# The first token tile's norm behind both mixers, moved in among the second tile's output products

## What was changed

TensorE's transposes of tile 0 behind each mixer are called from inside `output_rows`, ahead of the last block (`k == 1`) of the last load of tile 1, so ahead of the last two products (six matmuls); those of tile 1 stay behind the projection. ScalarE forms the root of tile 0, rounds tile 0, then turns to tile 1. VectorE adds the residual of tile 0 and scales it, adds the residual of tile 1, then splits tile 0 and scales and splits tile 1. The work of each instruction is the same.

```diff
-            def output_rows(loads, start=False, first_done=None):
+            def output_rows(loads, start=False, first_done=None, inside=None):
...
                         for k in range(2):
+                            if inside and end and tt == TT - 1 and k == 1:
+                                inside()
                             for half in range(2):
                                 last = product(bank(2 * tt + half), lambda w: src(w, k, tt),
...
-                output_rows([rows(2), rows(3)], first_done=proj_out[m])
+                output_rows([rows(2), rows(3)], first_done=proj_out[m], inside=inside)
...
-            mixer_projection(0, HG_OUT, [(mixed_ready, tt + 1) for tt in range(TT)])
-
-
-            transposed_norm(1)
+            mixer_projection(0, HG_OUT, [(mixed_ready, tt + 1) for tt in range(TT)], lambda: transposed_norm(1, (0,)))
+            transposed_norm(1, (1,))
...
-            mixer_projection(1, AT_OUT, [(o_evac, GROUPS * UNITS)] * TT)
-
-
-            transposed_norm(3)
+            mixer_projection(1, AT_OUT, [(o_evac, GROUPS * UNITS)] * TT, lambda: transposed_norm(3, (0,)))
+            transposed_norm(3, (1,))
...
             hi_mixed(0, HG_OUT)
-            inverse_norm(1, [(h_ready[1], 2), (h_ready[1], 4)])
-            hi_norm(1)
+            for tt in range(TT):
+                inverse_norm(1, [(h_ready[1], 2), (h_ready[1], 4)], tiles=(tt,))
+                hi_norm(1, (tt,))
...
             hi_mixed(1, AT_OUT)
-            inverse_norm(3, [(h_ready[3], 2), (h_ready[3], 4)])
-            for x, (dst, src, tt, q, b) in enumerate(NORM_PARTS[3]):
-                act.wait_ge(hn_transposed[3], x + 1)
-                nc.scalar.copy(hT_router[:, 4 * q:4 * q + 4, tt * P:(tt + 1) * P],
-                               bank(b).rearrange("p (a b) -> p a b", a=4)).then_inc(hT_ready[3], 1)
+            for tt in range(TT):
+                inverse_norm(3, [(h_ready[3], 2), (h_ready[3], 4)], tiles=(tt,))
+                for q in range(2):
+                    act.wait_ge(hn_transposed[3], 2 * tt + q + 1)
+                    nc.scalar.copy(hT_router[:, 4 * q:4 * q + 4, tt * P:(tt + 1) * P],
+                                   bank(4 + 2 * tt + q).rearrange("p (a b) -> p a b", a=4)).then_inc(hT_ready[3], 1)
...
             mixer_output(0, 1, HG_OUT)
-            scale_norm(1, [(hn, 1, 1)])
-            lo_norm(1)
+            residual(1, proj_out[0], HG_OUT + 3, (0,))
+            scale_norm(1, [(hn, 1, 1)], (0,))
+            residual(1, proj_out[0], HG_OUT + 3, (1,))
+            lo_norm(1, (0,))
+            scale_norm(1, [(hn, 1, 1)], (1,))
+            lo_norm(1, (1,))
...
             mixer_output(1, 3, AT_OUT)
-            scale_norm(3, [(hn, 0, 3)])
+            for tt in range(TT):
+                residual(3, proj_out[1], AT_OUT + 3, (tt,))
+                scale_norm(3, [(hn, 0, 3)], (tt,))
```

More of the change, by code:

```diff
@@ L524, in _, with transposed_norm @@
             mm = nc.tensor.matmul
-            def transposed_norm(n):
+            def transposed_norm(n, tiles=(0, 1)):
                 for x, (dst, src, tt, q, b) in enumerate(NORM_PARTS[n]):
+                    if tt not in tiles:
+                        continue
                     pe.wait_ge(hn_ready[n], x + 1)
@@ L581, in output_rows, with mixer_projection @@
                             last.then_inc(first_done, 1)
-            def mixer_projection(m, first, mixed_is_ready):
+            def mixer_projection(m, first, mixed_is_ready, inside):
                 for tt in range(TT):
@@ L882, in _, with inverse_norm @@
             own = Chain(act, act_own)
-            def inverse_norm(n, inputs, own=own):
-                for tt in range(TT):
+            def inverse_norm(n, inputs, own=own, tiles=(0, 1)):
+                for tt in tiles:
                     act.wait_ge(*inputs[tt])
@@ L903, in hi, with hi_norm @@
                 nc.scalar.copy(split[:, SPLIT_OF[n], 0, :], raw_of(n)).then_inc(hi_ready, 1)
-            def hi_norm(n):
+            def hi_norm(n, tiles=(0, 1)):
                 for x, (dst, src, tt, q, b) in enumerate(NORM_PARTS[n]):
+                    if tt not in tiles:
+                        continue
                     act.wait_ge(hn_transposed[n], x + 1)
@@ L1132, in lo, with scale_norm @@
                                 ALU.subtract).then_inc(split_ready, 1)
-            def scale_norm(n, rows):
-                for tt in range(TT):
+            def scale_norm(n, rows, tiles=(0, 1)):
+                for tt in tiles:
                     dve.wait_ge(rstd_ready[n], tt + 1)
@@ L1143, in scale_norm, with lo_norm @@
                                                    in1=gain[:, row, c], op0=ALU.mult, op1=ALU.mult).then_inc(hn_ready[n], 1)
-            def lo_norm(n):
+            def lo_norm(n, tiles=(0, 1)):
                 for x, (dst, src, tt, q, b) in enumerate(NORM_PARTS[n]):
+                    if tt not in tiles:
+                        continue
                     dve.wait_ge(hT_hi[n], x + 1)
@@ L1162, in mixer_output, with residual @@
                 lo(first + 4)
-                residual(n, proj_out[m], first + 3)
-            def residual(n, first_done, last_load):
-                for j in range(4):
+            def residual(n, first_done, last_load, tiles=(0, 1)):
+                for j in range(2 * tiles[0], 2 * tiles[-1] + 2):
                     tt, half = j // 2, j % 2
```

## The program it belongs to

```python
def rms_norm(x, g):
    xf = x.astype(jnp.float32)
    y = xf * lax.rsqrt(jnp.mean(xf * xf, axis=-1, keepdims=True) + EPS)
    return (y * g.astype(jnp.float32)).astype(x.dtype)

# in each layer
h = h + mixer(hn)              # the mixer ends in o.reshape(B, S, D_MODEL) @ w_out
hn = rms_norm(h, ffn_norm[layer])
h = h + swiglu(hn, ...)        # layer 0: (silu(hn @ w_gate) * (hn @ w_up)) @ w_down
h = h + moe_swiglu(hn, ...)    # layer 1: softmax(hn @ w_router), top 2 of 8 experts
```

## The kernel as it stood

| what | value |
|---|---|
| time, median of 3 runs | 1711.55 us (1710.28 to 1716.87) |
| the profiled execution's own time | 1717.66 us |
| its span in the profile | 1715.8 us |
| TensorE matmul busy | 1635.6 us, 95% of the span |
| VectorE busy | 1322.3 us, 77% |
| ScalarE busy | 1001.7 us, 58% |
| share of DMA in the expert stage | 9 tenths |
| mean granted TensorE clock | 0.982 |

### Its profile

The page is one execution under the profiler, slowest core; times in us unless marked ns, Lnnn a source line. Parts: engine busy times, 40 slices in busy tenths (PEclk is TensorE's granted clock), DMA queues, the critical chain, the costliest instruction groups (busy, mean ns, idle before and its releaser), DMA issues.

```text
span 1715.8 us, 24785 instructions
## 1 busy us (share of the span) xinstructions
PE 1635.6 (95%) x9348; PEld 1415.9 (83%) x9348; DVE 1322.3 (77%) x1206; ACT 1001.7 (58%) x813; POOL 102.1 (6%) x47
## 2 busy tenths in 40 slices
PE   6997999989999999899999999999999999999997
PEld 6995999978888888778788788788788787888885
DVE  5675554578677776478888888888888888888886
ACT  4653433343333333357777777777777777777775
POOL 0000000003132231000000000000000000000000
PEclk9998999999999999889999999999999999999999
DMA  7352455535142232579999999999999999999992
GB/s 282 132 190 83 172 196 186 206 135 221 31 190 107 113 123 99 229 272 347 388 385 356 376 380 354 379 366 380 384 352 371 387 366 375 384 360 381 402 350 82
DMA packets 66235, 466.34 MB, mean 272 GB/s; under 512 B 7408, under 2 KB 7664, under 8 KB 11152
## 3 DMA queue, kind: packets, MB, share of 16 engines
q1 hardware_dynamic: 64224, 458.80, 69.2%
q0 software_dynamic: 1968, 6.95, 1.6%
HBM read 459.43 MB, written 6.29 MB: 271 GB/s over the span
## 4 chain that ended last, share of the span: by engine, by line
PE 58%; issue 34%; POOL 4%; DVE 2%; ACT 1%; POOLq 0%; DVEq 0%
PE ps L539 19%; PE ps L541 18%; PE ps L540 18%; POOL arena L1556 4%; PE ps L823 1%; ACT split L903 1%; DVE split L1131 1%; PE ps L715 0%; PE ps L775 0%; PE ps L811 0%; PE ps L741 0%; DVE frarena L1477 0%; PE ps L729 0%; ACT hn L888 0%; PE ps L589 0%
## 5 line engine op out<-in xcount | busy, mean ns | idle before, releaser
L1131 DVE TENSOR_TENSOR split<-raw,split 128x2048 fp32r<-128x2048 f32 x373 | 861.2, 2314 | 193.2 <-ACT split L903 190.5
L903 ACT CAST split<-raw 128x2048 fp32r<-128x2048 f32 x373 | 712.8, 1911 | 327.2 <-PE ps L541 326.5
L539 PE MATMUL ps<-split,frarena 128*128 128x512 f32 (+1 forms) x1624 | 621.8, 383 | 15.1 <-DVE frarena L1477 9.8
L540 PE MATMUL ps<-split,frarena 128*128 128x512 f32 (+1 forms) x1624 | 614.6, 378 | 0.0
L541 PE MATMUL ps<-split,frarena 128*128 128x512 f32 (+1 forms) x1624 | 614.5, 378 | 0.0
L539 PEld LDWEIGHTS ps<-split,frarena 128*128 128x128 f32 x1624 | 305.4, 188 | 75.5 <-DVE split L1131 11.1
L541 PEld LDWEIGHTS ps<-split,frarena 128*128 128x128 f32 x1624 | 305.3, 188 | 59.8
L540 PEld LDWEIGHTS ps<-split,frarena 128*128 128x128 f32 x1624 | 305.6, 188 | 55.7
L539 PE MATMUL ps<-hT,split 128*128 128x256 f32 x672 | 189.8, 282 | 14.3 <-DVE arena L1309 8.2
L540 PE MATMUL ps<-hT,split 128*128 128x256 f32 x672 | 187.5, 279 | 0.0
L541 PE MATMUL ps<-hT,split 128*128 128x256 f32 x672 | 187.3, 279 | 0.0
(11 more groups left out here) (203 smaller groups left out, 1326.6 us busy)
## 6 DMA issues: line engine op xcount, KB each, us to landing
raw<-in_moe_w_gate SPq DMA_DIRECT2D x96, 1024.0 KB, 6.0
raw<-in_moe_w_up SPq DMA_DIRECT2D x96, 1024.0 KB, 6.3
raw<-in_moe_w_down SPq DMA_DIRECT2D x88, 1024.0 KB, 6.3
raw<-in_w_kv SPq DMA_DIRECT2D x24, 1024.0 KB, 6.3
raw<-in_hgrn_w_in SPq DMA_DIRECT2D x16, 1024.0 KB, 5.7
cst<-in_moe_w_up SPq DMA_DIRECT2D x16, 1024.0 KB, 6.4
cst<-in_moe_w_down SPq DMA_DIRECT2D x16, 1024.0 KB, 5.2
raw<-in_dil_w_q SPq DMA_DIRECT2D x12, 1024.0 KB, 5.8
```

The source lines that it names most:

```text
L539: mm(out, stationary(0), moving(0), start=start, stop=False, **more)
L540: mm(out, stationary(0), moving(1), start=False, stop=False, **more)
L903: nc.scalar.copy(split[:, SPLIT_OF[n], 0, :], raw_of(n)).then_inc(hi_ready, 1)
L1131: v.tensor_tensor(split[:, s, 1, :], raw_of(n), split[:, s, 0, :].bitcast(F32), ALU.subtract).then_inc(split_ready, 1)
```

## Expected

Where the change acts, tile 1's serial chain and not TensorE was taken as the bound; TensorE limits both stages behind. Delays of 0.9 to 1.0 us per mixer gave 1711.55 + 1.9, about 1713.4 us, range 1709 to 1718.5.

## On the chip

Change in run time: +0.23%.

The changed kernel took 1718.16 us (median of 18 executions, 1716.16 to 1725.79), the kernel before, timed beside it 18 times, 1715.34 us (1710.28 to 1718.32). The ratio is 1.0023, with a 95% interval of 1.0012 to 1.0033: slower by 3.9 us, between 2.1 and 5.7 (the two medians differ by 2.8 us, the two means, 1718.63 and 1714.48, by 4.2). The 1711.55 us known ahead of the change came from three executions and was a low one. Timed again later, the same change had a ratio of 1.0019 (1.0006 to 1.0031).

A forecast was written before the change was run, and what follows sets the result against it.

The forecast's parts named there:

- the chain: Between each mixer's output projection and the next stage: token tile 1's serial steps from residual add, 7.1 us, then 6.35 us.
- tile 0's work was not on the chain: Behind each mixer: no link of tile 1's sequence stands behind tile 0's work, so moving that removes nothing the start waits for.
- eight transposes take about 0.9 us: On TensorE ahead of tile 1's last six matmuls: delay of 0.9 to 1.0 us per mixer, from four weight loads at 0.42 us.
- the scaling comes in time: VectorE's scaling of tile 0, 0.7 us a half after the root at 165.70, is ready for the transposes near 166.8.
- TensorE should hardly wait: In tile 1's projection: tile 0's transposes near 166.8 find their scaled input ready, so almost no wait is added.
- this overlap: Behind the mixer: VectorE's remainders overlap slightly, but the last waits for its own rounding anyway, so no gain.
- the sentence on the slower side: Both gaps: TensorE idles nearly 4 us; longer low clock or late scaling adds 2 to 4 us each, near 1720 us.

## Review

### Why the prediction had the chain right and the size of the loss wrong

The prediction was 1713.4 us, 1.9 us over the kernel before: no gain, because nothing that tile 0's norm did had stood in the way, and a loss of 0.9 to 1.0 us at each mixer, because tile 0's eight transposes now delay tile 1's last product. The measured loss was 3.9 us (2.1 to 5.7), twice as much, and 3.3 us in a second timing (ratio 1.0019, 1.0006 to 1.0031). The time itself, 1718.16 us, lay just inside the range of 1709 to 1718.5; of its 4.8 us above 1713.4, 3.8 are the base, which had been 1711.55 us in three executions and was 1715.34 us in eighteen.

**The main cause of the loss is the time that TensorE spends on tile 0's transposes ahead of tile 1's last product, together with a lower mean clock of TensorE that comes with it.** Tile 1's residual add came 6.62 us behind tile 0's, and not 5.50. With the transposes alone put back behind the projection it was 5.50 us again, and the kernel took 1716.45 us, 1.0009 times the kernel before (0.9998 to 1.0020; the new order on VectorE and ScalarE may so cost something too). With eight useless transposes alone put into the kernel before at that spot, it took 1718.58 us, 1.0028 times (1.0014 to 1.0043): the whole loss, with nothing else of the change. With sixteen useless transposes more at each mixer of the changed kernel, tile 1's residual adds came 3.5 us later in all, and the time rose by 2.7 us by the ratios and by 3.8 by the medians.

**Right but for 0.3 us: tile 0's work was not on the chain.** From tile 1's residual add to the first feed-forward product there were 7.09 us before and 7.24 after, although tile 0's scaling, transposes and rounding had been taken out of that stretch. Only where useless matmuls had kept TensorE's clock up did the change shorten it, from 6.92 to 6.60 us, by two remainders of tile 0 on VectorE; the prediction had seen this overlap and called it slight. **Right: eight transposes take about 0.9 us.** Eight that wait for nothing delayed tile 1's residual add by 0.87 us at the first mixer and 0.89 at the second.

**Failed, the smaller part: "the scaling comes in time" and "TensorE should hardly wait".** The first half of the scaling did come in time, and the transposes started 0.23 us behind the product ahead of them. The second four waited 0.24 us for the second half. By the prediction's numbers it was close: with the root at 165.70 and 0.7 us a half the second half ends at 167.1, and the first four transposes, from 166.8, at 167.2. But they began 3.92 us behind tile 0's residual add, and not 4.1. So the delay at each mixer was 1.12 us. Another 0.15 us came from the moment at which the clock fell: tile 1's own transposes took 1.97 us, and not 1.82. A longer rest isn't the reason. They took 1.97 us also with the eight useless transposes alone, where the rest before them was 0.55 us as in the kernel before, and 1.37 us in one execution behind a rest of 3.91 us. Together that is 1.27 us at the first mixer and 1.28 at the second, 2.55 us in place of 1.9. In the one trace 0.6 us of it had come back by the second mixer (529.49 against 530.11 us from the first feed-forward product to the next mixer's residual add), in part because the clock rose after some 14 slow feed-forward matmuls and not after 18; the router started 1.93 us later, counted from the first mixer's residual add.

**The step that failed for the most part: TensorE's clock was no term of the sum.** It stood only in the sentence on the slower side. Set beside each other on one chip, the executions of the changed kernel had a mean granted clock of 0.9817 and those of the kernel before 0.9842 (standard errors 0.0006 and 0.0004). What that is worth shows in 86 executions of the kernel before: the 30 with a clock of 0.986 or more took 1711.83 us in the mean, the 21 with 0.982 or less 1717.56 us, and a straight line through all gives 1.03 us for 0.001. By that line 0.0025 are an estimated 2.6 us. With the 1.9 us by which the router started later it makes 4.5 us, against 3.9 and 3.3 measured, within both intervals (some of the 1.9 us is itself time at the low clock, so the two overlap a little). With the useless transposes alone, 2.07 us from tile 0's residual adds to the next stages and 0.0026 of clock make 4.7 us, against 4.8.

Where the clock is lost is only partly shown. Some executions of the kernel before are lucky: 26 of its 104 took less than 1712 us. Of 99 executions of the changed kernel and of all variants with delayed or reordered work and without useless matmuls in TensorE's rests none did, and the 30 of the changed kernel were all above 1715 us. Three places of luck are seen in traces. The same router products took 6.99 us in one execution, where the clock had fallen before them, and 4.69 us in another, where it fell in their course. Behind the same last wait of 1.80 us, the last products took 6.00 us in one and 4.40 in another. And from about 130 us on, ahead of anything that the change touches, the clock was low for 13.6 us in the trace of the kernel before and for 20.5 in one of the changed kernel. The Trainium skill, in "TensorE: Matmul & The Clock Gate", section "What's actually happening", says that the activity window runs freely and that the cost is therefore "run-variable"; these differences agree. Behind the first mixer the clock was low for 6.9 us in the trace of the kernel before and for 6.8 in that of the changed kernel, and around the router for 23.9 us in both. So these two traces don't show the lower mean clock at the places of the change; it seems to be a matter of how often executions are lucky, and why the change makes luck rarer stays open.

Two explanations were tried, and neither is settled. One is the kind of work. Four matmuls in place of the eight useless transposes, for the same delay, had a clock of 0.9830 and a ratio of 1.0016 against 0.9816 and 1.0028. That fits what the Trainium skill says in the same page, section "Part 4: PE-mode transpose", namely that transposes don't count as busy in the way of other matmuls; but the intervals of the ratios overlap, and sixteen transposes more left the clock at 0.9817. The other is TensorE's longer rest. With matmuls of no use in TensorE's rests, the changed kernel had a clock of 0.9874 and took 1712.75 us, 0.9988 times the kernel before (0.9979 to 0.9998), although its stretches from tile 0's residual add to the next stage were still 0.6 us longer than in the kernel before, at each mixer (13.22 against 12.59 us, 12.47 against 11.85). That shows that the rests cost clock; but the eight useless transposes alone made no rest longer and cost as much clock as the change. With the change at one mixer only, the clock was 0.9835 (ratio 1.0016) for the first and 0.9843 (1.0006) for the second, against 0.9843 for the kernel before, and this difference is within the noise.

### What to carry to other kernels

Work moved forward into an engine that is the bound there delays the last result of that stage by its full length, and by any wait for what it reads, so it pays only if the stage behind had waited for that work; look for the row whose wait ended last and see whose work it is. Here the chain was that of the tile that comes last, and what was put ahead of its last product came out at the end. For a change of some tenths of a per cent, take the base from as many executions as possible and read the mean clock of the executions beside their times, since one profile may hide such a loss entirely.

### What the runs showed of the hardware

- The mean granted clock of TensorE varies between executions of one kernel, here from 0.980 to 0.989 in 86 executions. Those at 0.986 or more took 5.7 us less in the mean than those at 0.982 or less, more than the whole change.
- With matmuls that nobody reads in the rests behind both mixers, the changed kernel had a clock of 0.9874, not 0.9817, and took 1712.75 us, not 1717.72 to 1718.16. For the kernel before the clock rose from 0.9842 to 0.9864, but the gain in time (ratio 0.9988, 0.9971 to 1.0004) isn't clear of noise. The router's 32 small products took 3.74 and 4.59 us in these two traces, 6.99 in the kernel before, and 4.69 in a lucky execution without such matmuls.
- Eight float32 transposes of 128x128 that wait for nothing, among products of 512 columns and at a granted clock of 1.00, delayed what stood behind them by 0.87 us; sixteen by 1.75 us.
